# First token tiles on ScalarE's queue, the first of them in halves behind the norm weights, with five zero products in front

**Trace summary.** One profiled execution on the slowest core, in us unless ns is written; L12 is line 12 of the kernel. 1 busy time (PEld: TensorE's weight loads), 2 busy tenths in 40 slices (PEclk: granted clock), 3 DMA queues, 4 the chain that ended last, 5 costly groups with the idle time before them and its releaser, 6 DMA issues.

```text
span 1082.2 us, 12989 instructions; the slowest of 8 cores (1078.9 to 1082.2 us)
## 1 busy us (share of the span) xinstructions
PE 1064.0 (98%) x5060; PEld 873.8 (81%) x5060; DVE 783.4 (72%) x1010; ACT 471.3 (44%) x622; POOL 68.6 (6%) x50
## 2 busy tenths in 40 slices
PE   7999999999999999999999999999999989999997
PEld 5888888888888888888888888787879969887886
DVE  5897788787787877665655762688664686868986
ACT  7543333333333333433543543014212465668774
POOL 0000000000000000000200221200100310033000
PEclk8999999999999999999999999999999999999999
DMA  8204465475376434687666643233111153999991
GB/s 253 79 1 156 175 199 181 146 248 168 126 249 188 140 117 146 193 263 234 189 190 204 190 141 118 79 117 117 50 49 40 56 179 117 313 352 334 346 344 60
DMA packets 60461, 185.22 MB, mean 171 GB/s; under 512 B 5232, under 2 KB 5488, under 8 KB 50288
## 3 DMA queue, kind: packets, MB, share of 16 engines
q1 hardware_dynamic: 60400, 184.39, 51.8%
HBM read 151.60 MB, written 32.24 MB: 170 GB/s over the span
## 4 chain that ended last, share of the span: by engine, by line
PE 94%; POOL 2%; DVE 2%; DMA 1%; ACT 1%; issue 0%; SPq 0%; DVEq 0%
PE PS L1106 12%; PE PS L1105 12%; PE PS L1104 12%; PE PS L1078 6%; PE PS L1080 6%; PE PS L1079 6%; PE PS L1334 5%; PE PS L1336 5%; PE PS L1335 5%; PE PS L1145 3%; PE PS L1147 3%; PE PS L1146 3%; PE PS L1044 1%; PE PS L1045 1%; PE PS L1046 1%; PE PS L1165 1%
## 5 line engine op out<-in xcount | busy, mean ns | idle before, releaser
L1612 DVE TENSOR_TENSOR sl<-sr,sh 128x1024 fp32r<-128x1024 f32 x77 | 94.9, 1236 | 59.9 <-ACT sh L608 59.5
L608 ACT ACTIVATE sh<-sr 128x1024 fp32r<-128x1024 f32 x77 | 81.2, 1060 | 101.9 <-DMA sr<-hid_ops 101.9
L1105 PE MATMUL PS<-tl_t,op_h 128*128 128x512 f32 x320 | 124.7, 390 | 0.0
L1104 PE MATMUL PS<-th_t,op_h 128*128 128x512 f32 x320 | 124.6, 389 | 0.0
L1078 PE MATMUL PS<-sh 128*128 128x512 f32 x308 | 119.8, 389 | 0.0
L1079 PE MATMUL PS<-sl,sh 128*128 128x512 f32 x308 | 119.8, 389 | 0.0
L1080 PE MATMUL PS<-sh,sl 128*128 128x512 f32 x308 | 119.8, 389 | 0.0
L1104 PE MATMUL PS<-XH,op_h 128*128 128x512 f32 x240 | 94.7, 394 | 0.0
L1105 PE MATMUL PS<-XL,op_h 128*128 128x512 f32 x240 | 94.6, 394 | 0.0
L639 ACT ACTIVATE u<-PS 128x512 f32<-128x512 f32 x57 | 34.1, 599 | 129.4 <-PE PS L1106 129.4
L1617 DVE TENSOR_TENSOR wgu_rest<-wgu_raw,op_h 128x512 fp32r<-128x512 f32 x80 | 55.0, 687 | 43.3 <-ACT op_h L626 43.2
(11 more groups left out here) (478 smaller groups left out, 2434.0 us busy)
## 6 DMA issues: line engine op xcount, KB each, us to landing
wgu_raw<-in_wgu SPq DMA_DIRECT2D x21, 1024.0 KB, 6.3
sr<-hid_ops SPq DMA_DIRECT2D x77, 256.0 KB, 3.5
hid_ops<-hs SPq DMA_DIRECT2D x10, 1792.0 KB, 9.9
raw_G<-in_w_tail SPq DMA_DIRECT2D x12, 1024.0 KB, 15.6
sr<-wd_sums SPq DMA_DIRECT2D x44, 256.0 KB, 3.0
raw_A<-in_w_tail SPq DMA_DIRECT2D x9, 1024.0 KB, 15.8
sr<-in_wd SPq DMA_DIRECT2D x33, 256.0 KB, 3.2
raw_E<-in_w_tail SPq DMA_DIRECT2D x8, 1024.0 KB, 15.7
```

Of the source, the lines that this page charges most:

```text
L608: nc.scalar.activation(step_high[n % 7][:], step_raw[n % 7][:], ACT.Copy).then_inc(gu_hi, 1)
L1104: mm(o, h[:, k], x_ops_h[j][:, k], start=k == 0 and j in (0, 1, 3), stop=False, skip_group_check=on)
L1105: mm(o, h[:, k], x_ops_l[j][:, k], start=False, stop=False, skip_group_check=on)
L1612: tt(step_rest[n % 7][:], step_raw[n % 7][:], step_high[n % 7][:].bitcast(F32), ALU.subtract).then_inc(gu_lo, 1)
```

**Timings so far.**

| what | before |
|---|---|
| time, three runs | 1084.4, 1102.4 (median), 1224.95 us |
| time of the profiled execution | 1083.96 us |
| its span, slowest core | 1082.2 us |
| spans of the eight cores | 1078.9 to 1082.2 us |
| mean granted TensorE clock of the cores | 0.995 to 0.998 |
| TensorE busy | 1064.0 us (98%) |
| VectorE busy | 783.4 us (72%) |
| ScalarE busy | 471.3 us (44%) |
| TensorE's share of the chain that ended last | 94% |

**Reference program.**

```python
def rms_norm(x, g):
    xf = x.astype(jnp.float32)
    y = xf * lax.rsqrt(jnp.mean(xf * xf, axis=-1, keepdims=True) + NORM_EPS)
    return (y * g.astype(jnp.float32)).astype(x.dtype)

def swiglu(h, w_gate, w_up, w_down):
    return (jax.nn.silu(h @ w_gate) * (h @ w_up)) @ w_down

def reference(x, mem, ffn1_norm_g, ffn1_w_gate, ffn1_w_up, ffn1_w_down, ...):
        h = rms_norm(x, ffn1_norm_g[layer])
        x = x + 0.5 * swiglu(h, ffn1_w_gate[layer], ffn1_w_up[layer], ffn1_w_down[layer])
        ...
        h = rms_norm(x, ffn2_norm_g[layer])
        x = x + 0.5 * swiglu(h, ffn2_w_gate[layer], ffn2_w_up[layer], ffn2_w_down[layer])
    return rms_norm(x, final_norm_g)
```

**Patch.** Two of the first loads change places and the rest change queues. SyncE now issues the norm weights first, then the four quarters of the weights of chunk 0, and holds the weights of chunk 1 and all that follow until five high parts of X are written. ScalarE issues all token tiles before its own work, the first tile as two transfers of 512 tokens. The high and the low part of tile 0 are made in two halves, and TensorE waits for each half by itself. The counts of later waits grow by one. Five zero products stand in front where there were three.

```diff
@@ -262,7 +262,7 @@
 
         s_par_wdt, s_cst_rope, s_out = (sem(n) for n in ("s_par_wdt", "s_cst_rope", "s_out"))
         s_first_mem_gfin, s_gu_part = sem("s_first_mem_gfin"), [sem(f"s_gu_part{i}") for i in range(2)]
-        s_x = [sem(f"s_x{i}") for i in range(8)]
+        s_x, s_x_second = [sem(f"s_x{i}") for i in range(8)], sem("s_x_second")
         s_gu, s_wp = ([sem(f"{n}{i}") for i in range(2)] for n in ("s_gu", "s_wp"))
         s_wd = [sem(f"s_wd{i}") for i in range(2)]
         s_own = sem("s_own")
@@ -394,14 +394,11 @@
 
         @block.sync
         def _(sp):
+            sp.dma_start(par[:, 0:CONVW], par_d[:, 0:CONVW]).then_inc(s_par_wdt, 16)
             sp.dma_start(wgu_raw[:, 0, 0:2], wgu1[0, :, 0:2]).then_inc(s_first_mem_gfin, 16)
-            sp.dma_start(X[:, 0], xT[:, 0]).then_inc(s_x[0], 16)
-            sp.dma_start(par[:, 0:CONVW], par_d[:, 0:CONVW]).then_inc(s_par_wdt, 16)
-            for k in range(1, KT):
-                sp.dma_start(X[:, k], xT[:, k]).then_inc(s_x[k], 16)
-                if k % 2 and k < 7:
-                    q = (k + 1) // 2
-                    sp.dma_start(wgu_raw[:, 0, 2 * q:2 * q + 2], wgu1[0, :, 2 * q:2 * q + 2]).then_inc((s_gu_part + s_gu)[q - 1], 16)
+            for q in range(1, 4):
+                sp.dma_start(wgu_raw[:, 0, 2 * q:2 * q + 2], wgu1[0, :, 2 * q:2 * q + 2]).then_inc((s_gu_part + s_gu)[q - 1], 16)
+            sp.wait_ge(x_hi, 5)
             sp.dma_start(wgu_raw[:, 1], wgu1[1]).then_inc(s_gu[1], 16)
             sp.dma_start(par[:, CONVW:NPAR], par_d[:, CONVW:NPAR]).then_inc(s_cst_rope, 16)
             sp.dma_start(cst[:], cst_d).then_inc(s_cst_rope, 16)
@@ -582,13 +579,20 @@
                     last = nc.scalar.activation(t_sum[name][:, k], quadrant(X, quarter_of)[:, k], ACT.Copy, scale=par[:, G_FFN1 + k:G_FFN1 + k + 1])
                 last.then_inc(signal, 1)
 
+            nc.scalar.dma_start(X[:, 0, 0:HALF], xT[:, 0, 0:HALF]).then_inc(s_x[0], 16)
+            nc.scalar.dma_start(X[:, 0, HALF:S], xT[:, 0, HALF:S]).then_inc(s_x_second, 16)
+            for k in range(1, KT):
+                nc.scalar.dma_start(X[:, k], xT[:, k]).then_inc(s_x[k], 16)
             for k in range(KT):
                 if k % 2 == 0:
                     split_gu(0, (k // 2,))
                 if k == 0:
                     act.wait_ge(s_par_wdt, 16)
                 act.wait_ge(s_x[k], 16)
-                nc.scalar.activation(XH[:, k], X[:, k], ACT.Copy, scale=par[:, G_FFN1 + k:G_FFN1 + k + 1]).then_inc(x_hi, 1)
+                for a, b in (((0, HALF), (HALF, S)) if k == 0 else ((0, S),)):
+                    if k == 0 and a:
+                        act.wait_ge(s_x_second, 16)
+                    nc.scalar.activation(XH[:, k, a:b], X[:, k, a:b], ACT.Copy, scale=par[:, G_FFN1 + k:G_FFN1 + k + 1]).then_inc(x_hi, 1)
                 if k >= 5:
                     act.wait_ge(sq_added, k - 4)
                 nc.scalar.activation(sq_first[:, (k - 1) % 4] if k else ssum_first[:], X[:, k], ACT.Square).then_inc(sq_done, 1)
@@ -1018,7 +1022,7 @@
 
 
             pe.wait_ge(pool_own, 1)
-            for n in range(3):
+            for n in range(5):
                 mm(PS[:, 7], hs[:, 0, 0:P], hs[:, 0], start=True, stop=True)
 
             def root_rows(n):
@@ -1100,7 +1104,7 @@
                 o, h, l = PS[:, product_bank(c, j)], op_h[:, n % 4], operand(n, True)
                 for k in range(4):
                     if c == CS and X_OPS[j] in t_low and k % 2 == 0:
-                        pe.wait_ge(x_lo, KT + {2: 0, 3: 2, 4: 4, 6: 6}[j] + k // 2 + 1)
+                        pe.wait_ge(x_lo, KT + 1 + {2: 0, 3: 2, 4: 4, 6: 6}[j] + k // 2 + 1)
                     mm(o, h[:, k], x_ops_h[j][:, k], start=k == 0 and j in (0, 1, 3), stop=False, skip_group_check=on)
                     mm(o, h[:, k], x_ops_l[j][:, k], start=False, stop=False, skip_group_check=on)
                     last = mm(o, l[:, k], x_ops_h[j][:, k], start=False, stop=k == 3, skip_group_check=on)
@@ -1108,8 +1112,8 @@
 
             for k in range(KT):
                 weights_split(0, k)
-                pe.wait_ge(x_lo, k + 1)
                 for u in range(2):
+                    pe.wait_ge(x_lo, k + 2 if k or u else 1)
                     unit_tile(u, k)
             for k in range(KT):
                 weights_split(1, k)
@@ -1148,7 +1152,7 @@
 
                 if b == 0:
                     for p in (0, 1, 2, 3, 8, 9, 10, 11, 4, 5, 6, 7, 12, 13, 14, 15):
-                        pe.wait_ge(x_lo, 2 * KT + p + 1)
+                        pe.wait_ge(x_lo, 2 * KT + 1 + p + 1)
                         last = tile(*piece_of(p))
                 else:
                     for k in range(KT):
@@ -1556,7 +1560,11 @@
             for k in range(KT):
                 if k % 2 == 0:
                     split_gu(0, (k // 2,))
-                low_x(k + 1, G_FFN1, k, slice(0, S))
+                if k:
+                    low_x(k + 2, G_FFN1, k, slice(0, S))
+                else:
+                    for half in range(2):
+                        low_x(half + 1, G_FFN1, 0, slice(half * HALF, (half + 1) * HALF))
                 if 2 <= k < 6:
                     add_squares(k - 1)
             for q in range(3):
@@ -1569,7 +1577,7 @@
                 if ready:
                     dve.wait_ge(x_ready, ready)
                 else:
-                    dve.wait_ge(x_hi, KT + {"t1": 1, "t3": 2}[name])
+                    dve.wait_ge(x_hi, KT + 1 + {"t1": 1, "t3": 2}[name])
                 g = G_FFN1 + 4 * (base[1] == "2")
                 for k in range(4):
                     last = stt(out=t_sum[name][:, k], in0=quadrant(X, base)[:, k], scalar=par[:, g + k:g + k + 1], in1=t_sum[minus][:, k],
@@ -1579,7 +1587,7 @@
             def t_rest(name, parts=range(2)):
                 dve.wait_ge(x_ready, 3)
                 for part in parts:
-                    dve.wait_ge(x_hi, KT + 2 + {"t2": 0, "t1": 2, "t4": 4, "t3": 6}[name] + part + 1)
+                    dve.wait_ge(x_hi, KT + 3 + {"t2": 0, "t1": 2, "t4": 4, "t3": 6}[name] + part + 1)
                     k = slice(2 * part, 2 * part + 2)
                     tt(t_low[name][:, k], t_sum[name][:, k], t_high[name][:, k].bitcast(F32), ALU.subtract).then_inc(x_lo, 1)
 
@@ -1766,7 +1774,7 @@
 
             def piece_low(p):
                 k, half = piece_of(p)
-                low_x(2 * KT + 2 + p + 1, G_MIX, k, slice(half * HALF, (half + 1) * HALF))
+                low_x(2 * KT + 3 + p + 1, G_MIX, k, slice(half * HALF, (half + 1) * HALF))
 
             def split_weights(b):
                 high, low = hi_lo(b)
```

**After the run.** About level: a run takes 0.17% more time than it did.

| | before | after |
|---|---|---|
| median of 23 runs each | 1084.02 us | 1085.82 us |
| ratio of after to before | | 1.0017, 95% interval 1.0011 to 1.0023 |
| profiled execution, its time | 1083.96 us | 1086.10 us |
| its span, slowest core | 1082.2 us (core 5) | 1084.3 us (core 3) |
| spans of the eight cores | 1078.9 to 1082.2 us | 1079.1 to 1084.3 us |

The change makes the kernel slower by 0.17%, some 1.9 us. In some executions, whatever the kernel, the cores of one die or of both run at a lower granted clock and take longer; ratios leave these out, and where all executions of a kernel fell in that state only the first 20 us of its trace are used.

A forecast was written before the change was run, and what follows sets the result against it. TensorE was taken to bound the kernel, held by its inputs at the start; 1.7 us from an earlier first product plus 2.4 us of clock, less up to 1 us of small waits, off 1083.96 us: 1080.5 us, range 1076 to 1100.

The forecast's parts named there:

- the first half should be ready near 9.7 us: Start of the kernel: with norm weights first and the first tile in halves, its first half is ready near 9.7 us.
- the first product near 10.0 us: TensorE's start: the first product follows the zeros near 10.0 instead of 11.76 us, a gain of 1.7 us.
- The way to the other side: ScalarE held by its nine transfers as long as SyncE (9.09 us) or longer: first product near 15 us, lower clock, 1087 us.
- The norm weights: At the start their landing held ScalarE's high part until 9.14 us, 4.65 us idle; issued first, they should end that wait.
- The zeros: TensorE before the first product: six zero entries took 5.45 us, ten take some 8.7, until about 10.0 us.
- The forecast gap of nothing: Between zeros and first product: TensorE was to go on without a gap, where before it idled 5.0 us.
- The clock: First twelve products: without a gap the clock stays at its upper level, 2.8 instead of 5.2 us, 2.4 us gained.
- What is gained reaches the end: TensorE's waits up to 50 us hold nothing after that idle time, so the gain at the start reaches the end.
- inputs that are 3.6 us ahead: Third low part, written at 16.11 us, its products at 19.7: 3.6 us in hand, so inputs hardly take anything back.

**Why the prediction was wrong.**

The prediction was 1080.5 us, about 4 us less than before; the kernel takes 1.9 us more, at a ratio of 1.0017. The time lies in the range given, the direction does not.

- **The cause of the loss.** The eight token tiles were moved to ScalarE's queue, and ScalarE is the engine that must make the first high part. Issuing its nine transfers held it until 10.03 us in the slowest core, and its table load of 1.28 us, which before had stood at 0.73 us, hidden behind the wait for data, came behind them. In all eight cores the first product starts 3.5 us after ScalarE's last issue. With the issues back on SyncE and the rest of the change kept, the first product comes at 8.5 us on the mean instead of 12.0, and the ratio to the kernel before is 0.9997 (0.9985 to 1.0008), against 1.0017 (1.0011 to 1.0023).
- **The step that failed** is "the first half should be ready near 9.7 us", and with it the first product near 10.0 us. In the slowest core ScalarE began that half at 11.89 us and the first product came at 13.52 us. The step put only the landing of the data in front of ScalarE's first high part. In the kernel before SyncE had issued the tokens and the weights of the first chunk until 9.05 us (the forecast read 9.09 us, which is where the next chunk's weights begin), and the tokens' part of that work was given to ScalarE; the sum put nothing for it, and nothing for the table load. Seven tiles took 8.36 us to issue. The way to the other side was named, ScalarE held by its nine transfers as long as SyncE had been, with a first product near 15 us and 1087 us as its time. That mechanism is what happened, at 13.52 us and 1085.8 us; it belonged into the sum. The Trainium skill (DMA: Bandwidth & Descriptors, section "Issuing engines are not separate DMA queues") says that transfers started by different engines run on the same 16 DMA engines, and that starting them from several engines saves only the time of initiating them, usually small beside the transfer itself. The trace agrees with the first half: between 5 and 20 us the share in which the transfer engines were busy is 0.91 to 1.02 with one queue and 0.95 to 0.99 with two. The time of initiating was not small here, 8.36 us for the seven, beside a median of 14.2 us from the issue of one to its landing, and it was moved onto the engine that was needed first.
- **The table load.** The Trainium skill (ScalarE: Activation LUTs, section "What ACT_TABLE_LOAD costs") gives about 1283 ns for one; the trace shows 1.28 us. Where it stands decides whether it costs: with a small copy that pulls the load between ScalarE's issues the first product came 0.8 to 1.0 us earlier on the mean of the cores; the kernel's time, at a ratio of 1.0010 (0.9994 to 1.0025), is too uncertain to tell.
- **The norm weights** did what was forecast: issued first, they landed at about 4.7 us in core 3, where before they held ScalarE until 9.14 us in the slowest core.
- **The zeros** were forecast to end at 10.0 us (six entries in 5.45 us give 9.1 us for ten, so rather 10.4 us); in the slowest core they end at 8.00 us, since their pace doubled while they ran. Their weight loads stand some 0.85 us apart up to 4.89 us and 0.43 us apart from 5.70 us on, the ratio of the two clock levels, 1.2 and 2.4 GHz; the granted clock of the profile reads 1.00 from 0 to 10 us and does not show this rise. The forecast gap of nothing became 5.52 us, 2.0 us of it by the earlier end of the zeros.
- **The clock**, 2.4 us of the forecast 4, was not gained in the slowest core. In the four cores of the changed kernel whose TensorE idled 2.1 to 3.4 us between zeros and products the granted clock from 10 to 20 us is 1.00; in the two slowest cores, idle for 5.5 and 5.9 us, it is 0.66. The slowest core sets the time.
- **"What is gained reaches the end"** holds in part. With all issues on SyncE the first product came 3.5 us earlier than in the changed kernel, and the kernel gained some 2.2 us on it. Against the kernel before, the first product came 1.7 us earlier and the ratio is 0.9997, no gain that can be told from none. The forecast had counted on inputs that are 3.6 us ahead and hardly take anything back; in that run's slowest core TensorE waited 2.6 us more behind its first product, 2.1 us of it at once, as the third tile held ScalarE until 15.24 us, where before ScalarE began it at 13.65 us. So the forecast gain of 4 us would have failed without the hold, too.

**What to carry to other kernels.**

Issuing a transfer takes time on the engine that does it; here 0.41 to 0.46 us each for the first four and up to 2.55 us for a later one. Put the long row of loads on an engine that has nothing to do at the start, and see in the timeline when the last issue ends. When an engine gets new work in front of its first instruction, look at what stood hidden there, such as a table load. And when a wait on one transfer is taken away, ask for the next one in line: here it was the issuing, then the first weights, then the later tiles.

**What the runs showed of the hardware that was not expected.**

- The pace of issuing. The first four issues of ScalarE in the slowest core, two of 256 KB and two of 512 KB, take 0.41 to 0.46 us each. The five later ones, all of 512 KB, take 0.83 to 2.55 us. Between cores of one execution the end of the nine differs by 3.1 us (6.99 to 10.08 us), and this spread is passed on to the first product whole.
- The first weights land later beside token transfers of another queue. The first weights, 256 KB issued at 1.20 us, let ScalarE start at 6.2 to 8.3 us when three token transfers went by the other queue at the same time, and at 4.4 to 6.3 us when all went by one. As the order of the issues changed too, the cause is not settled between queue and order.
- The pace of TensorE doubled during the zeros, between 4.89 and 5.70 us in the slowest core of the changed kernel, while TensorE did nothing but these zeros. The clock fell again after an idle time: granted 0.66 over 10 to 20 us behind 5.5 and 5.9 us of idleness, 0.83 behind 3.6 and 4.4 us, 1.00 behind 2.1 to 3.4 us. In the kernel before, with three zeros in place of five, 2.1 and 2.5 us of idleness already went with 0.85 and 0.83. The length of the idle time does not settle it: in one execution with five zeros and the table load between the issues, 2.9 us went with 0.83 and 3.1 us with 1.00.
